# A layer with 32 experts on eight cores: rows stationary in the expert up product, expert 0's slot freed early, loads moved across stage borders

## The diff under test

In the expert stage the up product takes the transposed rows as the stationary side and the weights as the moving side, 512 columns at a time: 16 matmuls of a block instead of 64. Its result has rows on the partitions; the gated product `hid` is transposed on TensorE (`hidden_T`, four transposes) and copied by ScalarE to `hgT`. Both transposes share one buffer each where the rows had two. O0 becomes the second block and always belongs to expert 0 (`own[:, 0:1]` is set to 1), slot 0 gets no replacement, and the load of expert 5 is issued after it. The O tables are built in one piece (`table_rest`) after block 2. In the final norm, ScalarE multiplies by the row scale and GpSimd by the gain, both formerly in one operation of VectorE. The loads of the first x and y tiles, of gx and of Wxq are issued ahead of the barrier between mixer and attention, and the buffers are laid out for that. At the start, wsTf and bs8 are loaded in step 11 instead, and Wv after the first eight x tiles are scaled. In the attention stage a query product comes ahead of a score product. In the routing, operations on two arrays of 128 columns become one on 256. Left out of the diff below: the layout of the buffers, names that follow from it, and the narrower waits that go with it.

```diff
+            order = [("S", 0), ("O", 0), ("S", 1), ("S", 2), ("S", 3), ("S", 4), ("O", 1), ("O", 2)]
+            for i in range(5, NE + 2):
                 if i < NE:
                     order.append(("S", i))
-                if i >= 2:
-                    order.append(("O", i - 2))
+                order.append(("O", i - 2))
             place = {blk: n for n, blk in enumerate(order)}
...
             pe.wait_ge(setup, N_SETUP)
-            pe.wait_ge(wkv_in, 48)
+            pe.wait_ge(wif_in, 16)
             gates(0)
             norm_bc(0)
             cums(0)
             gates_T(0)
             scales_bc(0)
+            pe.wait_ge(wkv_in, 16)
             for s in range(PS):
                 for i in range(8):
                     key_tile(s, i)
+                    if s == 0 and i == 0:
+                        pe.wait_ge(wkv_in, 32)
                     token_unit("v", s, i, v_ps)
                     if i == 0:
                         gates(s + 1)
...
+            def table_rest():
+                pe.wait_ge(oneh, 8)
+                pe.wait_ge(ob_v, 3)
+                for i in range(32):
+                    ins = pe.matmul(table_bank(4), lhsT=loB[:, i, :], rhs=hiB[:, i // 8, i % 8, :], start=i == 0, stop=i == 31)
                 ins.then_inc(tab_ps, 1)
...
+                if u < 8:
+                    if u == 0:
+                        pe.wait_ge(main_in, 160 + 80)
+                    query(u, 0)
                 if 0 <= v < 8:
                     scores(2 * v + 1)
-                if u < 8:
-                    if u == 0:
-                        pe.wait_ge(main_in, 128 + 80)
-                    query(u, 0)
...
+                if n:
+                    pe.wait_ge(bT_rdy, NCH + n)
                 for k in range(8):
-                    ins = pe.transpose(out=xbT_bank[n % 2][:, k * 128:(k + 1) * 128], in_=rowtile(n)[:, k * 128:(k + 1) * 128],
+                    ins = pe.transpose(out=xbT_bank[0][:, k * 128:(k + 1) * 128], in_=rowtile(n)[:, k * 128:(k + 1) * 128],
                                        identity=identb[:])
                 ins.then_inc(bT_ps, 1)
 
             def up(n):
                 kind, e = order[n]
                 pe.wait_ge(bT_rdy, NCH + n + 1)
-                pe.wait_ge(w_in[e % NW], 96 * (e // NW) + (48 if kind == "S" else 96))
+                pe.wait_ge(w_in[e % NW], 96 * (e // NW) + (48 if kind == "S" else 96) - (48 if e % NW == 0 and (kind, e) != ("S", 0) else 0))
                 if n >= 2:
                     pe.wait_ge(hg_rdy, n - 1)
                 for m in range(2):
                     w = wtile(n, m).rearrange("p (k f) -> p k f", k=8)
-                    for fc in range(4):
-                        for kc in range(8):
-                            ins = pe.matmul(banks[2 * (n % 2) + m][:, fc * 128:(fc + 1) * 128],
-                                            lhsT=w[:, kc, fc * 128:(fc + 1) * 128], rhs=xbT[n % 2][:, kc, :],
-                                            start=kc == 0, stop=kc == 7)
+                    for kc in range(8):
+                        ins = pe.matmul(banks[2 * (n % 2) + m][:], lhsT=xbT[n % 2][:, kc, :], rhs=w[:, kc, :],
+                                        start=kc == 0, stop=kc == 7)
                     ins.then_inc(up_ps, 1)
 
             def down(n):
                 w = wtile(n, 2).rearrange("p (k f) -> p k f", k=4)
-                pe.wait_ge(hg_rdy, n + 1)
+                pe.wait_ge(pT_rdy, NCH + n + 1)
                 for half in range(2):
                     if n:
                         pe.wait_ge((ob_a, ob_v)[half], n)
-                    elif half:
-                        pe.wait_ge(tab_v, 12)
+                    if n == 3 and half:
+                        pe.wait_ge(tab_v, 9)
                     for fc in range(4):
                         ins = pe.matmul(banks[4 + half][:], lhsT=hgT[n % 2][:, fc, :], rhs=w[:, fc, half * 512:(half + 1) * 512],
                                         start=fc == 0, stop=fc == 3)
                     ins.then_inc(dn_ps, 1)
 
+            def hidden_T(n):
+                pe.wait_ge(hg_rdy, n + 1)
+                pe.wait_ge(pT_rdy, NCH + n)
+                for k in range(4):
+                    ins = pe.transpose(out=xbT_bank[1][:, k * 128:(k + 1) * 128], in_=hid[:, k * 128:(k + 1) * 128],
+                                       identity=identb[:])
+                ins.then_inc(hT_ps, 1)
+
             rows_T(0)
             rows_T(1)
             up(0)
             for n in range(NBLK):
+                if n + 1 < NBLK:
+                    up(n + 1)
+                hidden_T(n)
                 if n + 2 < NBLK:
                     rows_T(n + 2)
-                if n + 1 < NBLK:
-                    up(n + 1)
-                if n == 0:
-                    for b in range(4, 8):
-                        table_part(b)
                 down(n)
+                if n == 2:
+                    table_rest()
...
+            def copy_hidden(n):
+                act.wait_ge(hT_ps, n + 1)
+                if n >= 2:
+                    act.wait_ge(dn_ps, 2 * (n - 1))
+                act.copy(out=flat(hgT[n % 2]), in_=xbT_bank[1][:, 0:512]).then_inc(pT_rdy, 1)
 
...
             silu_up(0)
             for n in range(NBLK):
+                if n + 1 < NBLK:
+                    silu_up(n + 1)
+                copy_hidden(n)
                 if n + 2 < NBLK:
                     copy_rows(n + 2)
-                if n + 1 < NBLK:
-                    silu_up(n + 1)
                 copy_down(n)
             for c in range(NCH):
                 s = stc[c % 3]
                 act.wait_ge(x2_rdy, 2 * NCH + 2 * c + 2)
                 table(AF.Ln)
-                if c >= 3:
-                    act.wait_ge(fnrm_v, c - 2)
                 act.activation(out=bjunk[:], in_=xf(c), func=AF.Square, accum_out=s[:, 0:1]).then_inc(nrm_a, 1)
-                act.wait_ge(nrm_a, 2 * NCH + 3 * c + 1)
+                act.wait_ge(nrm_a, 2 * NCH + 4 * c + 1)
                 act.activation(out=s[:, 1:2], in_=s[:, 0:1], func=AF.Ln, scale=1.0 / D, bias=epsc[:, 0:1]).then_inc(nrm_a, 1)
-                act.wait_ge(nrm_a, 2 * NCH + 3 * c + 2)
+                act.wait_ge(nrm_a, 2 * NCH + 4 * c + 2)
                 act.activation(out=s[:, 2:3], in_=s[:, 1:2], func=AF.Exp, scale=-0.5).then_inc(nrm_a, 1)
+                act.wait_ge(nrm_a, 2 * NCH + 4 * c + 3)
+                act.activation(out=xf(c), in_=xf(c), func=AF.Copy, scale=s[:, 2:3]).then_inc(nrm_a, 1)
...
+                for dst, src in ((pk, posb[:].unsqueeze(1)), (ek, biota[:, 0:NE].unsqueeze(1).unsqueeze(1)),
+                                 (gate2, ml2[:].unsqueeze(1))):
+                    rstep_(dve.tensor_tensor(out=tmpd[:], in0=m01[:], in1=src.to_broadcast([128, 2, 4, NE]), op=ALU.mult))
+                    rstep_(dve.tensor_reduce(out=dst[:, cs, :].rearrange("p a b -> p b a"), in_=tmpd[:], axis=AX.X,
+                                             op=ALU.add))
...
-            rstep_(dve.tensor_tensor(out=cmp1[:], in0=runcnt[:].unsqueeze(2).to_broadcast([128, NE, 16]),
+            make_indices(0, NE + 1)
+
+            def hidden(n):
+                dve.wait_ge(up_ps, 2 * n + 2)
+                dve.wait_ge(silu_rdy, n + 1)
+                if n:
+                    dve.wait_ge(hT_ps, n)
+                dve.tensor_tensor(out=hid[:], in0=banks[2 * (n % 2) + 1][:], in1=slt[n % 2][:],
+                                  op=ALU.mult).then_inc(hg_rdy, 1)
+
...
+            rstep_(dve.memset(own[:, 0:1], 1.0))
...
+            hidden(0)
...
+            hidden(1)
+            copy_down(0)
             for b in range(4, 8):
                 one_hot(b)
-                if b > 4:
-                    add_table(b - 1)
-            add_table(7)
-            make_indices(NE, NBLK)
-
-
-            def hidden(n):
-                dve.wait_ge(up_ps, 2 * n + 2)
-                dve.wait_ge(silu_rdy, n + 1)
-                if n >= 2:
-                    dve.wait_ge(dn_ps, 2 * (n - 1))
-                dve.tensor_tensor(out=flat(hgT[n % 2]), in0=banks[2 * (n % 2) + 1][:], in1=slt[n % 2][:],
-                                  op=ALU.mult).then_inc(hg_rdy, 1)
-
-            def copy_down(n):
-                dve.wait_ge(dn_ps, 2 * n + 2)
-                if n >= NOB:
-                    dve.wait_ge(ob_st[n % NOB], 16 * (n // NOB))
-                dve.tensor_copy(out=ob[n % NOB][:, 512:1024], in_=banks[5][:]).then_inc(ob_v, 1)
-
-            hidden(0)
-            for n in range(NBLK):
+            hidden(2)
+            copy_down(1)
+            hidden(3)
+            copy_down(2)
+            add_table(4)
+            make_indices(NE + 1, NBLK)
+            for n in range(3, NBLK):
...
-            def final_norm(c):
-                dve.wait_ge(nrm_a, 2 * NCH + 3 * (c + 1))
-                dve.scalar_tensor_tensor(out=xf(c), in0=xf(c), scalar=stc[c % 3][:, 2:3], in1=gf(), op0=ALU.mult,
```

(132 more changed lines are left out.)

27 lines of the change are left out of this document (10 added, 17 removed).

## What the kernel has to compute

```python
D_MODEL = 1024; N_EXPERTS = 32; MOE_TOPK = 2; EXPERT_FF = 512; MOE_BLOCK = 128
x = x + hybrid_mixer(rmsnorm(x, norm_mix_g), w_in, ..., w_out)
x = x + memory_cross_attention(rmsnorm(x, norm_x_g), rmsnorm(mem, norm_mem_g), w_xq, w_xkv, w_xo)
x = x + hierarchical_moe(rmsnorm(x, norm_moe_g), w_rg, b_rg, w_re, b_re, w1, w3, w2)
y = rmsnorm(x, norm_f_g)

def block_ffn(tok, e):                    # 128 rows of one expert
    xb = xt[tok]
    hb = silu(xb @ w1[e]) * (xb @ w3[e])  # 1024 -> 512
    return hb @ w2[e]                     # 512 -> 1024
# y[token] = sum over its two experts of gate * block_ffn row
```

## The kernel as it stood

| what | value |
|---|---|
| median of 3 runs | 2551.04 us |
| the profiled execution: time | 2550.28 us |
| its slowest core (core 4): span | 2549.2 us |
| spans of the eight cores | 2517.7 to 2549.2 us |
| busy: TensorE, weight load, VectorE, ScalarE, GpSimd | 70%, 43%, 48%, 43%, 35% |
| mean granted TensorE clock, the eight cores | 0.868 to 0.875 |

### One profiled run, no edit

How to read it: one execution, slowest core, us unless ns; L and a number is a source line. 1 busy time by engine, 2 the same in 40 slices (tenths; PEclk the granted TensorE clock), 3 DMA queues, 4 the chain that set the end, 5 groups by cost and what they waited for, 6 DMA issues and landing times.

```text
span 2549.2 us, 43960 instructions; the slowest of 8 cores (2517.7 to 2549.2 us)
## 1 busy us (share of the span) xinstructions
PE 1773.5 (70%) x13168; PEld 1108.0 (43%) x13368; DVE 1217.3 (48%) x2494; ACT 1086.0 (43%) x1955; POOL 886.6 (35%) x1001
## 2 busy tenths in 40 slices
PE   0798888988887987978974786742666666556640
PEld 0354444544443443444432555532555555445530
DVE  0567666656657567477461466665111111111118
ACT  1577767656654554545542544510212221112214
POOL 3434434433242541640533323010434443444320
PEclk9899999989999999999986887875878888788875
DMA  8577676877422622523418532127599999999959
GB/s 176 136 149 149 150 172 142 158 152 225 158 103 80 228 99 96 190 96 116 149 63 252 155 112 71 50 76 137 110 180 177 185 186 189 192 192 182 205 173 342
DMA packets 142981, 391.99 MB, mean 154 GB/s; under 512 B 34458, under 2 KB 65562, under 8 KB 120480
## 3 DMA queue, kind: packets, MB, share of 16 engines
q0 software_dynamic: 72144, 160.55, 36.9%
q1 hardware_dynamic: 56784, 186.67, 21.8%
q10 hardware_dynamic: 13824, 41.95, 4.8%
HBM read 680.56 MB, written 87.03 MB: 301 GB/s over the span
## 4 chain that ended last, share of the span: by engine, by line
PE 31%; DMA 26%; DVE 16%; issue 13%; POOL 7%; ACT 4%; DVEq 1%; SPq 1%; ACTq 0%; POOLq 0%
PE bank L556 9%; DMA s_wring_<-w2r 8%; PE bank L536 6%; DMA s_wring<-w2r 6%; DVE s_cacc L1612 5%; PE bank L955 4%; DMA s_xTs<-xT_seq 4%; PE bank L662 2%; DMA s_yin<-x1s 2%; PE bank L836 2%; DMA s_rowS<-xn3d,s_row_i 1%; PE bank L969 1%; DVE s_Cm L1630 1%; PE bank L780 1%; POOL s_xTb L2159 1%
## 5 line engine op out<-in xcount | busy, mean ns | idle before, releaser
L1612 DVE SCALAR_TENSOR_TENSOR s_cacc<-s_pre,s_convw,s_cacc 128x512 f32<-128x512 f32 x480 | 369.6, 770 | 34.8 <-DVE s_cacc L1612 1.4
L556 PE MATMUL bank<-s_wsb,s_xTb 128*128 128x512 bf16 x1491 | 353.3, 384 | 35.0 <-DMA s_wsb<-wst 8.5
L2090 DVE TENSOR_TENSOR s_hgT<-bank,s_silu 128x512 bf16<-128x512 f32 x64 | 44.2, 692 | 530.6 <-PE bank L955 530.6
L2159 POOL TENSOR_SCALAR s_xTb<-s_xTs,s_gmix 128x512 bf16<-128x512 f32 x128 | 211.0, 1649 | 152.9 <-DMA s_xTs<-xT_seq 148.5
L955 PE MATMUL bank<-s_xbT,s_wring_ 128*128 128x128 bf16 x2304 | 165.8, 244 | 121.0 <-DMA s_wring_<-w2r 121.0
L556 PEld LDWEIGHTS bank<-s_wsb,s_xTb 128*128 128x128 bf16 x1536 | 146.5, 99 | 196.4 <-issue 49.1
L955 PE MATMUL bank<-s_xbT,s_wring 128*128 128x128 bf16 x1792 | 138.4, 253 | 121.8 <-DMA s_wring<-w2r 96.3
L955 PEld LDWEIGHTS bank<-s_xbT,s_wring_ 128*128 128x128 bf16 x2304 | 161.1, 111 | 123.2 <-issue 123.2
L1058 ACT ACTIVATE s_cacc<-s_pre,s_convb,s_convw 128x512 f32<-128x512 f32 x160 | 129.6, 810 | 169.0 <-DVE s_pre L1602 168.6
L536 PE MATMUL bank<-s_xTb,s_Wk 128*128 128x512 bf16 x736 | 190.7, 400 | 5.2 <-ACT s_mnT L1198 2.7
L556 PE MATMUL bank<-s_Wv,s_xTb 128*128 128x512 bf16 x746 | 183.9, 386 | 7.4 <-DVE s_pre L1602 5.7
(11 more groups left out here) (314 smaller groups left out, 3329.9 us busy)
## 6 DMA issues: line engine op xcount, KB each, us to landing
s_wsb<-wst SPq DMA_DIRECT2D x74, 1024.0 KB, 5.2
s_xt<-xseq ACTq DMA_DIRECT2D x64, 512.0 KB, 5.8
s_xTs<-xT_seq SPq DMA_DIRECT2D x128, 256.0 KB, 5.1
s_wring_<-w1r POOLq DMA_DIRECT2D x18, 1024.0 KB, 13.3
s_wring_<-w3r POOLq DMA_DIRECT2D x18, 1024.0 KB, 19.5
s_wring_<-w2r POOLq DMA_DIRECT2D x18, 1024.0 KB, 24.8
wst<-w_in POOLq DMA_DIRECT2D x16, 1024.0 KB, 15.8
s_wring<-yk SPq DMA_DIRECT2D x32, 512.0 KB, 12.9
```

The source lines that it names most:

```text
L556: ins = pe.matmul(bk[:], lhsT=xin(s)[:, kc, c * 128:(c + 1) * 128], rhs=w[:, kc, off:off + 512], start=kc == 0, stop=kc == 7)
L1612: dve.scalar_tensor_tensor(out=cacc[n % 4][:], in0=pre[n % 4][:, j:j + 512], scalar=convw[:, ci, j:j + 1], in1=cacc[n % 4][:], op0=ALU.mul ...
L2159: pool.tensor_scalar(out=xin(s)[:, kc, :], in0=xTs[n % 2][:], scalar1=gmix[:, kc:kc + 1], scalar2=None, op0=ALU.mult).then_inc(xTb_rdy, 1)
```

## Forecast, written ahead of the run

The prediction took the expert stage from 1835 to 2435 us as bound by weight transfers (DMA share 1.01). Its terms of -35, -10, -10, -2 and -4 summed to -61 us, so 2490 us, range 2462 to 2520.

## On the chip

The kernel now needs 1.5% more time.

The changed kernel takes 2588.2 us (median; 2579.21 to 2593.14) where the one before takes 2548.55: ratio 1.0147, 95% interval 1.0109 to 1.0184. It is 1.5% slower; 2490 was predicted. The kernel before, executed again beside the experiments, took 2559.97 us (median) beside the first four and 2552.03 beside the last two, so a difference between two experiments is to be taken from their ratios to it rather than from their times.

What follows compares the result with a forecast made beforehand.

Steps and rivals of the forecast that it cites:

- Expert stage, -35: Hole before the transfer-bound expert stretch: expert 5's load issued earlier fills it, one load (22 us) leaves the stretch: -35 us.
- The up product, 0 to -5: Expert stage: wide products with added transposes and a copy act only on an engine waiting for weights: 0 to -5 us.
- strongest way to the other side: Expert stage: each of 64 blocks' longer chain delays the next load by 1.5 to 2 us, some 110 us: 2600 us.
- Tail, -4: Tail after the experts: VectorE loses a third of its 59 us, but DMA share is already 0.93: -4 us.
- Start, -10: Kernel start: the 14.27 us wait for wsTf moves away, second weight matrix leaves the first x tiles' queue: -10 us.
- Step to attention, -10: Mixer to attention: chain sits in yin loads, one of 22.05 us, behind weights now fetched before the barrier: -10 us.
- Routing, -2: Routing: half as many small operations give -2 us.

## Looking back

### Why the prediction was wrong

The prediction summed five gains to -61 us and 2490; measured are +40 us and 2588.2. **The main cause is a step that it did not have in its sum, a cost put at nothing without a reason: in the attention stage a query product was moved ahead of the second score product of each round.** With that order alone undone the changed kernel takes 0.9963 of the kernel before instead of 1.0147 (2551.1 us instead of 2588.2), and with that order alone put into the kernel before, it takes 1.0154 of it (2591.09 us against 2552.03). TensorE works its products in the order written. In one round of the slowest core it waits for ScalarE in either order, 12.16 and 1.53 us before and 13.31 us after; the old order used the end of that wait for the 1 us of scores, and VectorE and ScalarE then made the softmax while the query product's 5.5 us ran. In the new order the query product waits for a copy that ScalarE issues behind the exponentials of the first scores, the second scores come behind the query product, and their softmax lies open: seven waits for the scaled probabilities, 25.4 us in all, where there were three and 10.0. From the first exponential to the first transpose of the probabilities the eight rounds take 110.9 us instead of 81.7, and 110.3 with the order alone put into the kernel before. Attention differs by the same 29 us between the two orders (249.9 and 278.8 us). The products and their number are the same, which is why nothing in a sum of durations shows it. The time of the slowest core moved by more than the stage, 39 to 47 us by the ratios; that remainder isn't explained.

The steps that the sum had:

- *Expert stage, -35, by sending expert 5's weights early: the step failed.* Load 5 (the issue of expert 5's weights) did go out 30 us earlier from the stage's start, but load 6 went out 3 us later (135.8 against 132.7 us), so the queue ran dry again behind load 5: DMA share 0.41, 0.74, 0.10 in three stretches after, and 0.66 over the 133 us from the slowest core's first up product on, the same 0.66 as before. From load 6 to load 31 it is 541 us in both. I took it that one load less meant 22 us less. But load 6 waits for block O1, the overflow block whose weights are fetched over a used slot (a replacement); this fetch needs the indices, which VectorE now makes behind its first gated products, and so it went out at 99.2 us instead of 83.7. On the slowest core its last matrix then took 16.67 us to land, O1's last product ended 34 us after the fetch went out, and GpSimd issued 9 us of other transfers ahead of load 6. With the index work put ahead of the first gated products the replacement went out 6.5 us earlier but O1 started only 3.2 and load 6 2.4 us earlier, and the time shows nothing. On cores 0 to 3 of the changed kernel O1's up product follows the one ahead of it with no wait for weights, so there an earlier fetch alone would bring nothing. The stage took 6 us more instead of 35 less.
- *The up product, 0 to -5 and not in the sum: sign not borne out.* A block's products take 3.62 us in the new form and 3.74 in the old at the same clock: both stream 64 x 128 = 16 x 512 = 8192 columns. The Trainium skill, "TensorE: Matmul & The Clock Gate", section "Step-by-step: what each phase is for", has the throughput go by the columns fed in, one a cycle; the trace agrees. Between load 6 and load 31 an expert takes 21.7 us both before and after, at a DMA share of 1.01 in both: bound by transfers, as the prediction said. With the old form put back the stage took 748.8 us instead of 757.1; with it put back beside the old query order and the old norm it took 744.3 instead of 748.9 on cores 4 to 7. So the added transposes and copies seem to cost 4 to 8 us over the stage, hardly more than its scatter (with the new form unchanged it took 754.6 to 759.1 in three kernels, on cores 4 to 7 748.9 to 755.8), and not the 110 that the prediction named as its strongest way to the other side.
- *Tail, -4: wrong sign, +12.* The step was that VectorE loses a third of its 59 us. It lost a third of its operations, but the other 32 went from 1.28 to 2.2 us on average, singly to 3.37, beside GpSimd's multiplications. With the norm back on VectorE the tail is 83.2 instead of 93.1 us and the kernel takes 1.0053 of the kernel before instead of 1.0147. The Trainium skill, "SBUF — State Buffer", section "Who interferes with whom", says that a VectorE instruction with two SBUF inputs contends with a GpSimd instruction that reads SBUF; both are of that kind here and the trace agrees: all 115 operations over 3 us overlap a multiplication of GpSimd.
- *Start, -10: nothing came.* The first wait, 14.27 us for wsTf, is gone, and TensorE's first product starts at 43 us instead of 55 (medians). But on all eight cores its second step in the mixer waits for the scaled x tiles of that step in both kernels (7.03 us before and 4.12 after on the slowest core), and starts at about 78 us instead of 76.5. (A wait of 13.89 us for Wv, whose load had been moved back, falls ahead of that.)
- *Step to attention, -10: right, and undersized.* The first query product starts 15 us sooner after the mixer's end.
- *Routing, -2: right in sign, as far as can be told.* Without the order's cost, attention takes 249.9 us against 257.3; with it, 278.8 against 283.8. The 5 to 7 us belong to the merged operations or to the new layout; they weren't told apart.

The mixer's end, 14 us later as a median, is not explained. In five other kernels with the changed mixer it lies at 1344 to 1350 us, with the old mixer at 1341 twice, so half of the 14 or more may be scatter. Whether GpSimd's first additions for the attention, which now run before the barrier, cost some of the rest was not tried.

### What to carry to other kernels

On an engine that works in order, moving one product is a change of every wait behind it: before moving it, list what each of the two waits for, and what the other engines do while the moved one runs. A product that covers another engine's softmax must stay between the scores and the use of the probabilities. Filling a hole in a saturated queue gains only if the next transfer behind the filler comes earlier too, so follow the chain to the second and third load. And work taken off VectorE to GpSimd is only off if the two don't slow each other; put the duration of the ones that stay into the sum.

### What was not expected of the hardware

- VectorE's two-input operation on 128x1024 f32 took 1.28 us alone and up to 3.37 us beside GpSimd's product on the same shape, while GpSimd's took 2.34 us at least and 3.32 at most. One third fewer operations on VectorE made it busier: 70.1 us against 59.34.
- The gathers of the first rows, issued at 1755.70 to 1763.22 us on the slowest core, behind nine weight transfers issued since 1734.26, landed only as TensorE's first expert products began, the last of them after 30.90 us in the chain of waits. In the kernel before they went out equally late, 21 us after the first load, and the first up product stood 59.6 us after that load, against 60.8 in the changed one. Whether the nine transfers hold the gathers back was not tried.
